# Attention scores issued one map at a time and value products of two heads in one matmul

## The edit

Scores are issued for one map at each step, latent and then context part, after the exp of the map two steps earlier. The product with v of the two heads of a unit becomes one matmul per key tile: 128 columns of v (both heads) as stationary operand and the transposed maps of both heads, 256 columns, as moving operand. It gives each head's map times each head's v; of the 128 x 256 output the two diagonal blocks are used. They are copied out by two ScalarE instructions of 64 partitions instead of one of 128.

```diff
@@ TensorE, attention
-                    if n < NMAP and n % 2 == 0:
+                    if n < NMAP:
+                        m = MAPS[n]
+                        ps = pair[n % 2]
                         if n >= 2:
-                            pe.wait_ge(exp_done, NMAP * l + n)
-                        two = [(MAPS[n + x], pair[x]) for x in range(2)]
-                        last = [None, None]
-                        for lat in range(2 if MAPS[n]["t"] < TT - 1 else 1):
-                            for x, (m, ps) in enumerate(two):
-                                kp, kn, t = m["kp"], m["kn"], m["t"]
-                                q = qk[kp:kp + kn, m["q"], t * P:(t + 1) * P]
-                                if t == TT - 1:
-                                    last[x] = pe.matmul(ps[:, 0:NCTX], q, qk[kp:kp + kn, m["k"], NLAT:TOK],
-                                                        start=True, stop=True)
-                                elif lat == 0:
-                                    pe.matmul(ps[:, 0:NLAT], q, qk[kp:kp + kn, m["k"], 0:NLAT], start=True, stop=True)
-                                else:
-                                    last[x] = pe.matmul(ps[:, NLAT:TOK], q, kc[kp:kp + kn, m["cc"], :], start=True,
-                                                        stop=True)
-                        for x in range(2):
-                            last[x].then_inc(score_done, 1)
+                            pe.wait_ge(exp_done, NMAP * l + n - 1)
+                        kp, kn, t = m["kp"], m["kn"], m["t"]
+                        q = qk[kp:kp + kn, m["q"], t * P:(t + 1) * P]
+                        if t < TT - 1:
+                            pe.matmul(ps[:, 0:NLAT], q, qk[kp:kp + kn, m["k"], 0:NLAT], start=True, stop=True)
+                            last = pe.matmul(ps[:, NLAT:TOK], q, kc[kp:kp + kn, m["cc"], :], start=True, stop=True)
+                        else:
+                            last = pe.matmul(ps[:, 0:NCTX], q, qk[kp:kp + kn, m["k"], NLAT:TOK], start=True, stop=True)
+                        last.then_inc(score_done, 1)
...
+                        both = slice(it["vcol"] - 64, it["vcol"] + 64)
+                        out = psum[:, 6 + u % 2, 0:2 * P].rearrange("p (h q) -> p h q", h=2)
                         nb = TT if it["t"] < TT - 1 else 1
                         for b in range(nb):
-                            for hh in range(2):
-                                vs = slice(it["vcol"] - 64 + 64 * hh, it["vcol"] + 64 * hh)
-                                v = vN[:, TT - 1 if nb == 1 else b, vs] if b < TT - 1 else vc[:, vs]
-                                last = pe.matmul(psum[64 * hh:64 * hh + 64, 6 + u % 2, 0:P], v,
-                                                 probT[:, u % 2, hh, b * P:(b + 1) * P],
-                                                 start=(b == 0), stop=(b == nb - 1))
+                            v = vN[:, TT - 1 if nb == 1 else b, both] if b < TT - 1 else vc[:, both]
+                            last = pe.matmul(out, v, probT[:, u % 2, :, b * P:(b + 1) * P],
+                                             start=(b == 0), stop=(b == nb - 1))
@@ ScalarE, attention
-                        act.activation(oT[:, UNITS[u]["chunk"], tok], psum[:, 6 + u % 2, 0:P],
-                                       ACT.Copy).then_inc(o_evac, 1)
+                        for hh in range(2):
+                            half = slice(64 * hh, 64 * hh + 64)
+                            last = act.activation(oT[half, UNITS[u]["chunk"], tok],
+                                                  psum[half, 6 + u % 2, P * hh:P * hh + P], ACT.Copy)
+                        last.then_inc(o_evac, 1)
```

## The computation

```python
# A: 6 heads, neighbourhood window with a bias and all context keys in one softmax
s_lat = einsum(q_row, k_blk) * scale + bias;  s_ctx = einsum(q_row, k_ctx) * scale
p = softmax(concatenate([s_lat, s_ctx]));     oa = p[:nk] @ v_blk + p[nk:] @ v_ctx
# B: 4 heads, two maps of width 32 each, mixed before the product with v
p = softmax(einsum(q, k) * scale);            ob = (p[:, :, 0] - lam * p[:, :, 1]) @ v
# C: 6 query heads on 2 key/value heads
oc = softmax(einsum(q, k) * scale) @ v
# context tokens (the fifth tile) read context keys only
```

## Baseline

| | |
|---|---|
| median of 3 runs | 5090.95 us (5090.1 to 5102.09) |
| profiled execution, its own time | 5102.09 us |
| its span in the profile | 5100.3 us |
| TensorE matmuls busy | 3820.1 us (75%) |
| VectorE busy | 2829.5 us (55%) |
| ScalarE busy | 1444.8 us (28%) |
| GpSimd busy | 1398.6 us (27%) |

### Profiler output for the unedited kernel

One profiled execution on the slowest core, in us unless ns is written; L12 is line 12 of the kernel. 1 busy time (PEld: TensorE's weight loads), 2 busy tenths in 40 slices (PEclk: granted clock), 3 DMA queues, 4 the chain that ended last, 5 costly groups with the idle time before them and its releaser, 6 DMA issues.

```text
span 5100.3 us, 42883 instructions
## 1 busy us (share of the span) xinstructions
PE 3820.1 (75%) x14332; PEld 1753.3 (34%) x14332; DVE 2829.5 (55%) x6023; ACT 1444.8 (28%) x4223; POOL 1398.6 (27%) x1477
## 2 busy tenths in 40 slices
PE   7787779887777777777767776867777777777776
PEld 1364436222222222323234544432222222222222
DVE  2443365665675766745455334556657567575444
ACT  1224422222223222222222334222222222322222
POOL 1001200233343333433320111003333334333332
PEclk9886779999999999999988758989999999999999
DMA  7210012999999999999951000119999999999997
GB/s 253 72 40 1 1 54 73 389 407 406 417 414 416 416 406 413 401 416 401 418 188 50 15 1 17 63 68 410 412 412 416 411 419 406 420 416 395 406 419 290
DMA packets 214077, 1460.21 MB, mean 286 GB/s; under 512 B 23968, under 2 KB 24224, under 8 KB 49248
## 3 DMA queue, kind: packets, MB, share of 16 engines
q0 software_dynamic: 186496, 1355.11, 65.1%
q1 hardware_dynamic: 27360, 102.37, 5.9%
HBM read 1453.19 MB, written 4.19 MB: 286 GB/s over the span
## 4 chain that ended last, share of the span: by engine, by line
PE 41%; DMA 37%; DVE 12%; ACT 6%; issue 4%; SPq 0%; POOL 0%; ACTq 0%; DVEq 0%; POOLq 0%
DMA work<-expert_dram,work 29%; PE psum L656 17%; PE psum L448 10%; DMA hT<-expert_dram,work 7%; DVE work L1243 4%; PE psum L543 3%; PE psum L560 2%; PE psum L460 2%; PE psum L575 2%; ACT work L863 2%; PE psum L515 2%; DVE work L983 1%; ACT work L853 1%; ACT work L776 1%; PE psum L485 1%
## 5 line engine op out<-in xcount | busy, mean ns | idle before, releaser
L656 PE MATMUL psum<-work 128*128 128x512 f32 x3416 | 1606.1, 614 | 535.2 <-ACT work L863 535.2
L1243 DVE SCALAR_TENSOR_TENSOR work<-work,psum 128x1024 f32<-128x1024 f32 x854 | 1041.2, 1220 | 866.8 <-DMA work<-expert_dram,work 856.5
L1301 POOL DMA_INDIRECT work<-expert_dram,work x854 | 823.5, 964 | 1506.2 <-PE psum L656 1334.7
L656 PEld LDWEIGHTS psum<-work 128*128 128x128 f32 x3416 | 626.4, 193 | 1502.7 <-ACT work L863 866.5
L656 PE MATMUL psum<-hT,work 128*128 128x512 f32 x1704 | 810.1, 619 | 329.0 <-ACT work L863 329.0
L853 ACT ACTIVATE work<-work,xinv 128x2 f32<-128x2 f32 x640 | 189.1, 295 | 2390.5 <-DVE work L1243 1573.5
L1243 DVE SCALAR_TENSOR_TENSOR hT<-hT,psum 128x1024 f32<-128x1024 f32 x426 | 519.5, 1220 | 448.4 <-DMA hT<-expert_dram,work 448.1
L1301 POOL DMA_INDIRECT hT<-expert_dram,work x426 | 418.2, 982 | 864.0 <-PE psum L656 693.7
L656 PEld LDWEIGHTS psum<-hT,work 128*128 128x128 f32 x1704 | 315.0, 194 | 815.9 <-ACT work L863 496.3
L448 PE MATMUL psum<-hT,split 128*128 128x128 f16 (+1 forms) x2880 | 430.9, 310 | 58.0 <-DVE hT L1018 58.0
L863 ACT ACTIVATE work<-const,work 128x128 f32<-128x128 f32 x1280 | 434.1, 386 | 0.0
(11 more groups left out here) (152 smaller groups left out, 2771.3 us busy)
## 6 DMA issues: line engine op xcount, KB each, us to landing
ring<-w_mod_dram SPq DMA_DIRECT2D x96, 512.0 KB, 4.9
ring<-w_in_dram SPq DMA_DIRECT2D x40, 512.0 KB, 3.6
ring<-w_query_dram SPq DMA_DIRECT2D x32, 512.0 KB, 3.5
work<-expert_dram,work POOLq DMA_INDIRECT x854, 8.5
ring<-w_out_dram SPq DMA_DIRECT2D x16, 512.0 KB, 3.6
hT<-expert_dram,work POOLq DMA_INDIRECT x426, 8.5
work<-rpb_dram POOLq DMA_DIRECT2D x4, 1344.0 KB, 19.7
xT<-xT_dram SPq DMA_DIRECT2D x1, 2560.0 KB, 11.5
```

Of the source, the lines that this page charges most:

```text
L656: last = pe.matmul(out[:, cols_], diag[:, n % NDIAG, :], rows[n % NBUF][:, D + 512 * half:D + 512 * half + 512], start=(s == 0), stop=(s = ...
L1243: dve.scalar_tensor_tensor(u, u, 1.0, pair[t % 2], ALU.mult, ALU.mult, accum_out=act_in[:, s:s + 1]).then_inc(dot_done, 1)
L1301: pool.indirect_dma_start(rows[n % NBUF], None, a[f"expert{l}"], bass.IndirectOffsetOnAxis(expert[:, t % 2, s:s + 1], 0)).then_inc(row_in[ ...
```

## A guess before measuring

Bound: the loop through two score buffers, with TensorE waiting for ScalarE in every pair. Savings of 2 x (23 + 35) = 116 us, of which 105 was kept, gave 4985 us, range 4945 to 5130.

## Timing with the edit

Change in run time: +0.84%.

The changed kernel took 5134.5 us (median of 4 runs, 5132.1 to 5137.3) against 5090.5 us: a ratio of 1.0084, 95% interval 1.0065 to 1.0102. It is slower by 0.84%, above the range of the prediction. The ratios in this document are not exactly the quotients of the medians beside them; they differ by up to 0.2%. The profiled execution took 5135.75 us, with a span of 5133.9 us.

The account below looks back on a forecast made before the run.

Parts of the forecast that it names:

- the sum: Whole kernel: two layers, each saving 23 + 35 us, together 116 us, of which the prediction kept 105.
- 35 in the differential maps: Differential maps: a unit falls from 12.95 us at 1.2 GHz to 8.9 at 2.4 GHz, saving about 35 us a layer.
- 23 in the neighbourhood maps: Neighbourhood units with their context units: from about 111 us a layer to about 88, the clock staying up.
- nothing in the grouped-query maps: Grouped-query maps at 2.4 GHz: a unit of 5.71 us, 1.72 idle, then needs about 6.2 without waits: no gain.
- TensorE waits for ScalarE: Attention loop: both maps of a pair must be exponentiated before the next two scores start, a wait in every pair.
- most of the waits go: Attention loop: the pair wait is removed, since one map's scores run while the other is exponentiated.
- a TensorE without pauses is granted the full clock: Condition for 2.4 GHz in the differential maps (about 35 us a layer); also why the neighbourhood clock should stay up.
- the forecast's own unit: Grouped-query unit at 2.4 GHz: 5.71 us before; afterwards TensorE alone needs about 3.99 + 1.1 + 1.1 = 6.2.
- The other side: Differential stage stays at 1.2 GHz: 16 units of 17.8 us add 78, less 46 neighbourhood: about 5125 us; slower 0.23.

## Review

### Why the prediction was wrong

The prediction was 4985 us, range 4945 to 5130; the kernel took 5134.5 us.

**Main cause of the outcome.** The change made TensorE the engine that is nearly always busy, and gave it more time than it took out of its waits. Per layer, TensorE's busy time in the attention went from 217 to 294 us and its idle time from 97 to 39 us: +77 - 58 = +19 us, twice 38.8 us of the measured 44. The added time is what ran side by side before: two maps' latent scores, on different rows of the array, took 2.08 us together at 1.2 GHz, and one map alone now takes 2.07 us; the two heads' products took 2.40 us a unit at 1.2 GHz and now up to 4.63 us. The Trainium skill says the same on its page "TensorEngine Tiling (Array Packing)", Key Properties: different tiles of the array can execute matmuls in parallel. These rows agree, so a score that fills 32 or 64 rows has its whole length as price once its partner is moved away from it. The loss does not come from a lower clock: the granted clock rose in all three head groups (0.75 to 0.79, 0.52 to 0.68, 0.88 to 0.93), and where both kernels were granted 1.00 a full neighbourhood unit grew from 6.44 to 7.41 us and a full grouped-query unit from 5.71 to 6.67 us.

**Where the sum missed.** The forecast was a saving of 58 us a layer: 35 in the differential maps, 23 in the neighbourhood maps, nothing in the grouped-query maps. Measured were 5.2, 5.0 and 9.2 us more, so the three terms missed by 40, 28 and 9 us. (The attention is 313.8 us a layer, not the 307 us that the prediction names; no term depends on it.)

**Right: that TensorE waits for ScalarE, and that most of the waits go.** The prediction said that TensorE waits for ScalarE in every pair, and that one map at a time removes the wait. The idle time in front of the latent scores, the wait that it named, fell from 25.1 to 4.5 us a layer. The larger one stood in front of the product with v, for ScalarE's copy of the transposed maps; it fell from 61.4 to 18.6 us, and what is left of it the forecast had at nothing.

**Wrong, and decisive: a TensorE without pauses is granted the full clock.** The prediction made this the condition of the 35 us a layer in the differential maps, and the reason for the 23 us in the neighbourhood maps ("TensorE no longer pauses, so the clock should stay up"). In the changed kernel the differential stage had TensorE busy for 110.9 of 121 us, and the granted clock was 0.68; the stage became 5.2 us longer (115.4 to 120.6 us). In the neighbourhood stage TensorE still paused (95.3 of 114 us busy), the clock was 0.79, and the stage became 5.0 us longer. That the clock is what was missing was measured: with the differential scores contracting over 128 rows instead of 32 (sums over four maps, so a kernel that shows a time only), with the same instructions and order, the clock there was 0.98 and the stage 86.5 us, 28.9 us shorter than before, near the forecast 35; the whole kernel was then faster than before, with a ratio of 0.9961 (0.9942 to 0.998). With the scores of all maps so, the clock was 0.95 to 1.00, a layer's attention 274.0 us instead of 333.2 us, and the kernel took 5009.0 us, a ratio of 0.9818 (0.9787 to 0.985). Of these 59 us about 8 are not the clock's, by an estimate from the rows: at 2.4 GHz the two latent score instructions of a map took 1.02 us with 128 rows and 1.12 us with fewer, and a layer has 80 such maps.

What this shows is the worth of the clock to the changed kernel, not that the change gains at 2.4 GHz. At that clock on both sides, the neighbourhood and grouped-query units above became about 1 us longer. For the differential maps it is open: the kernel before was granted 0.50 in its full units there.

The same step shows in another way. With the scores one map at a time and the product left as it was, TensorE was busy for 32.77 of 33 us at the start of the grouped-query maps and ran at 1.2 GHz throughout. The Trainium skill, in "TensorE: Matmul & The Clock Gate", What's actually happening, says that throttled is the default, that activity releases the throttle, and that it is set by how busy the engine has been. By that rule alone this stretch would run at 2.4 GHz; the measurement decides, and a high busy share in the profile did not foretell the level.

**Put at nothing: the grouped-query maps.** That they do not gain was right. But the forecast's own unit grew from 5.71 to 6.2 us at 2.4 GHz, and the sum took this as zero; the unit was 6.67 us, with 0.46 us of wait that the forecast had left out. The stage became 9.2 us longer (89.5 to 98.7 us) at a clock of 0.93, and with all scores over 128 rows, at a clock of 1.00, was still 1.4 us longer than before.

**Mis-sized: the neighbourhood maps.** Even with the clock at 0.95, in the run with all scores over 128 rows, they gained 10.6 us a layer (108.9 to 98.3 us), not 23. A full unit was 7.22 us there, against 6.44 us in the kernel before at the same clock: the product waits 1.53 us for a copy that ScalarE issues behind the exp of the next map, which waits for bias and maximum on VectorE.

**The other side named its price, and came near the time by luck.** The prediction's strongest way to be slower was that the differential stage, whose scores fill only 32 rows, stays at 1.2 GHz, at 5125 us. The condition came true in part, and the run with 128 rows bears its reason out. The parts are others: it had the differential maps lose 39 us a layer and the neighbourhood maps gain 23, and they lost 5.2 and 5.0, with 9.2 in the grouped-query maps that it had at zero. Some differential units were granted 0.79 and took 11.8 us; those at 1.2 GHz throughout took 16.2 us, not 17.8.

**The two halves.** Alone, each was slower than the kernel before: the scores one map at a time took 5119.1 us (ratio 1.0035, 1.0015 to 1.0055), the 256-wide product 5165.7 us (ratio 1.0127, 1.0082 to 1.0171). So neither half pays for the other; but the product adds only about 6 us a layer to the serial scores (327.3 to 333.2 us), while the granted clock rises by 0.13 to 0.15 in each stage, against 31.8 us to the paired ones, where the clock rises by 0.02 to 0.12.

### What to carry to other kernels

Before a change takes apart matmuls that run side by side on parts of the array, price each one alone, from a row at either clock level: the partner was free, and a wait that is removed has to be larger than what the partner now costs. When a forecast needs the other clock level, make it a condition with a price of its own, and read the granted clock of stretches in which TensorE already runs without gaps, or run a variant with the same instruction stream at the other level. Then compare the two kernels at one level, too: a gain that only the clock gives is not the change's own. A busy share near 100% says where the bound is, not at which clock.

### What the runs showed of the hardware that was not expected

TensorE ran for 33 us almost without a gap (32.77 us busy) at a granted clock of 0.50. Putting back a product that takes 2.40 instead of up to 4.63 us a unit at 1.2 GHz left TensorE's busy time of a layer where it was (295.1 against 294.0 us): the clock fell with it from 0.79, 0.68 and 0.93 to 0.64, 0.55 and 0.79 in the three stages. The same score instructions with 128 rows instead of 32 or 64 took about as long at 2.4 GHz (1.02 against 1.12 us for the two latent ones) and ran with the clock at 0.95 to 1.00. The neighbourhood stage was then granted 0.95 with TensorE busy for 73.2 of 99 us, and 0.64 with scores over 64 rows, products of 64 columns and TensorE busy for 99.8 of 113 us. So the runs show that matmuls which fill the array went with a higher clock, and a higher busy share did not; what it is in them that sets the level stays open.
